# Filler products of TensorE ahead of the gate units in a streamed mixture-of-experts layer

### What does this kernel compute?

```python
D_MODEL, SEQ, DEC_BATCH = 2048, 256, 8
N_EXPERTS, D_EXPERT, TOP_K = 32, 512, 2

def grouped_experts(x, e_idx, gate, w_gate, w_up, w_down):
    ...
    def expert_block(args):
        xblk, e = args
        return (jax.nn.silu(xblk @ w_gate[e]) * (xblk @ w_up[e])) @ w_down[e]

    yb = lax.map(expert_block, (xb, block_e)).reshape(n_slots, d) * slot_w[:, None]
    return jax.ops.segment_sum(yb, slot_tok, num_segments=n_tok + 1)[:n_tok]
```

### What does the change do?

Behind the wait for the expert's transposed rows and ahead of the first unit of the gate products, eight products of 128 columns are put on TensorE, for j = 1, 2 and 3 of each group. They write bank 7, and nothing reads them.

```diff
@@ -1073,6 +1073,7 @@
                         next_rows(j)
                     else:
                         pe.wait_ge(xe_ready, 2 * e + 2)
+                        keep_busy(8)
                         unit_products(j, "g", 0)
                         if j == 1:
                             pe.wait_ge(hidden_ready, e)
```

### What does the profiler show before the change?

One profiled execution on the slowest core, in us unless ns is written; L12 is line 12 of the kernel. 1 busy time (PEld: TensorE's weight loads), 2 busy tenths in 40 slices (PEclk: granted clock), 3 DMA queues, 4 the chain that ended last, 5 costly groups with the idle time before them and its releaser, 6 DMA issues.

```text
span 1443.1 us, 19987 instructions
## 1 busy us (share of the span) xinstructions
PE 1259.4 (87%) x8413; PEld 650.8 (45%) x8413; DVE 450.6 (31%) x887; ACT 223.4 (15%) x465; POOL 49.5 (3%) x36
## 2 busy tenths in 40 slices
PE   9999999999999998997787778787888777778777
PEld 7888888888788862222222122122222122122222
DVE  4322128674211043322321421232232232133132
ACT  3111232312000042110111011011001001011101
POOL 0000003141000001000000000000000000000000
PEclk9999999999999999998999998899899999899999
DMA  9965443659298349999999999999999999999997
GB/s 342 348 224 182 138 132 121 214 195 357 84 348 337 117 183 427 433 428 429 432 431 434 430 432 431 430 434 431 435 430 432 431 430 434 431 434 425 429 428 295
DMA packets 97601, 503.61 MB, mean 349 GB/s; under 512 B 5166, under 2 KB 75494, under 8 KB 81046
## 3 DMA queue, kind: packets, MB, share of 16 engines
q1 hardware_dynamic: 89746, 494.33, 84.4%
q10 hardware_dynamic: 7508, 8.06, 1.6%
q0 software_dynamic: 304, 0.61, 0.2%
HBM read 496.42 MB, written 6.59 MB: 349 GB/s over the span
## 4 chain that ended last, share of the span: by engine, by line
PE 55%; DMA 41%; DVE 2%; ACT 1%; issue 1%; SPq 1%; ACTq 0%; DVEq 0%
PE bank L695 30%; DMA ring<-in_w_gate 16%; DMA ring<-in_w_up 13%; DMA ring<-in_w_down 10%; PE bank L969 9%; PE bank L1009 4%; PE bank L909 2%; PE bank L1027 2%; DMA ring<-in_w_in 1%; PE bank L1024 1%; PE bank L1046 1%; DVE xa L1811 1%; PE bank L1040 1%; PE bank L986 0%; PE bank L786 0%
## 5 line engine op out<-in xcount | busy, mean ns | idle before, releaser
L969 PE MATMUL bank<-ring,bc 128*32 128x512 f32 x2048 | 272.3, 666 | 91.8 <-DMA ring<-in_w_gate 59.8
L695 PE MATMUL bank<-bc,ring 128*128 128x264 f32 x1536 | 350.9, 387 | 1.7 <-ACT cat L1177 1.3
L695 PEld LDWEIGHTS bank<-bc,ring 128*128 128x128 f32 x1536 | 288.1, 190 | 52.2 <-issue 2.3
L1811 DVE TENSOR_TENSOR xa<-xa,bank 128x512 f32<-128x512 f32 x192 | 119.8, 683 | 242.9 <-PE bank L1027 195.4
L969 PEld LDWEIGHTS bank<-ring,bc 128*32 128x32 f32 x2048 | 63.6, 118 | 268.1 <-issue 192.2
L695 PE MATMUL bank<-cat,ring 128*128 128x264 f32 x512 | 116.0, 387 | 0.0
L695 PEld LDWEIGHTS bank<-cat,ring 128*128 128x128 f32 x512 | 96.6, 190 | 19.0 <-issue 2.9
L1825 DVE COPY bc<-bank 128x512 f32<-128x512 f32 x32 | 22.1, 692 | 213.3 <-PE bank L969 213.3
L1009 PE MATMUL bank<-ring,cat 128*32 128x512 f32 x488 | 66.6, 666 | 20.0 <-DMA ring<-in_w_down 19.4
L909 PE MATMUL bank<-cat,bc 128*32 128x512 f32 x512 | 61.4, 597 | 13.5 <-DVE xa L1811 13.5
L1009 PE MATMUL bank<-ring,xa 128*32 128x512 f32 x512 | 61.4, 597 | 6.5 <-DVE bc L1828 3.3
(11 more groups left out here) (290 smaller groups left out, 986.3 us busy)
## 6 DMA issues: line engine op xcount, KB each, us to landing
ring<-in_w_gate SPq DMA_DIRECT2D x24, 4096.0 KB, 31.1
ring<-in_w_up SPq DMA_DIRECT2D x24, 4096.0 KB, 31.2
ring<-in_w_down SPq DMA_DIRECT2D x24, 4096.0 KB, 32.6
ring<-in_w_in SPq DMA_DIRECT2D x23, 2048.0 KB, 14.2
ring<-in_w_up SPq DMA_DIRECT2D x16, 2048.0 KB, 21.8
ring<-in_w_gate SPq DMA_DIRECT2D x15, 2048.0 KB, 30.1
ring<-in_w_down SPq DMA_DIRECT2D x13, 2048.0 KB, 29.8
ring<-in_w_out SPq DMA_DIRECT2D x8, 2048.0 KB, 16.6
```

The lines of the kernel that those rows point to most:

```text
L695: m = pe.matmul(bank[n % 3][:, 0:T], w[:, k, (i % TPU) * P:(i % TPU + 1) * P], src[:, k, :], start=n_k == 0, stop=n_k == KT - 1)
L969: m = pe.matmul(bank[b][c * C:(c + 1) * C, :], xeT[j % 2][:, k, :], w[:, x, :], start=i == 0 and x < 4, stop=i == 1 and x >= 4, skip_group ...
L1811: V.tensor_tensor(xa[:, t, cols], xa[:, t, cols], bank[to[n]][:, :], ALU.add).then_inc(mix_added, 1)
```

### How long did it take before?

| | |
|---|---|
| time, median of 3 runs | 1445.27 us (1444.51 to 1445.62) |
| the profiled execution, its own time | 1444.9 us |
| its span, first to last instruction | 1443.1 us |
| mean granted TensorE clock | 0.959 of full speed |
| TensorE matmul busy | 1259.4 us, 87% of the span |
| VectorE, ScalarE busy | 450.6 us, 223.4 us |
| moved by DMA | 503.61 MB, mean 349 GB/s |
| the chain that ended last | TensorE 55%, DMA 41% |

### Faster or slower?

Change in run time: +0.23%.

| | before | with the fillers |
|---|---|---|
| median, 14 runs each | 1444.51 us | 1448.19 us |
| lowest to highest | 1444.0 to 1445.73 | 1447.31 to 1449.42 |
| the profiled execution, its span | 1444.9, 1443.1 us | 1447.77, 1445.9 us |
| mean granted TensorE clock | 0.959 | 0.973 |

The ratio is 1.0023, with a 95% interval of 1.0016 to 1.0031: the change costs 3.7 us by the medians (1448.19 - 1444.51), and 2.3 to 4.5 us by the interval.

A forecast was written before the change was run, and what follows sets the result against it. The prediction took the last weight landing TensorE waits for (last expert's gate weights, 1395.38 us), plus what follows, as the bound. 1445.3 - 1.7 = 1443.6 us, put at 1443.8 us since the low clock may only move; range 1442.3 to 1446.1 us.

The forecast's parts named there:

- The step that failed: From the first expert group on, the weight stream at 432 GB/s sets the pace; fillers on TensorE hide behind it.
- The forecast's start: Time of the kernel before the change, 1445.3 us, from which the forecast took its gain of 1.7 us.
- The clock step: Last expert's first gate unit: a filler ahead holds the clock up, 3.58 us becomes 1.85; two chances in three.
- The tail term: From the last expert's gate weights, landing at 1395.38 us, to the end: 1.7 us saved by the higher clock.
- The filler's price: Eight 128-column products take about 1.72 us at full clock; they fit the 2.88 us idle ahead of the last expert.
- The rival named: Last expert: clock falls during the filler, which takes 3.4 us; the gate unit stays slow: 1445.9 us, no separate chance.

### Why was the prediction wrong?

The forecast was 1443.8 us, between 1442.3 and 1446.1, by a gain of up to 1.7 us from the clock in the tail. Measured were 1448.19 us, 3.7 us above before (ratio 1.0023, 1.0016 to 1.0031).

**The main cause.** The kernel loses its time in the first expert group, where two fillers, 4.1 us together, put off the next load of the weight stream and cost 3.3 us of the stream. With the fillers of the first group alone it took 3.7 us more than before; with those of the seven later groups alone, and TensorE's program kept at its length, 0.25 us more (ratio 1.0001). In the first group TensorE doesn't wait for weights, and SyncE's next loads wait until it has used up slots of the ring. The fillers of the second and third expert (2.02 and 2.05 us) put off one of these issues by 4.1 us, counted from the start of the group. The queues had loads in reserve for some 0.8 us of that time, and ran dry: in the two stretches of 4 us from 568 us on, the DMA engines moved 139 and 365 GB/s, where they had moved 438 and 406. From there to the last weights the stream is full, so what it loses here arrives late at the end: TensorE's first gate unit of the last expert starts at 1398.21 us in place of 1395.38 us, and 3.7 us later if both are counted from the start of the first group. With the two fillers twice as long the stream lost 6.9 us and the kernel took 7.9 us more; with one filler only, behind that load, it took 0.5 us more, which can't be told from nothing.

**The step that failed** is the first: "From the first expert group on, the stream of expert weights sets the pace [...] What it loses there to a low clock, or spends on fillers, hides behind the stream." Before the change the stream was indeed full from the first group on, and with it it stays so in the later groups. A full stream doesn't show that it has loads in reserve. The row read for it was of 1200 to 1300 us, and the change acts at 547 and 567 us as well, where TensorE was what the stream's next loads waited for. The trace of before had it to be read: no wait ahead of TensorE's products from 563 to 567 us, and a load issued within 0.1 us of the end of the products that set its slot free. The forecast's start, 1445.3 us, was the median of three runs and 0.8 us above that of fourteen; this makes the miss smaller, not larger.

**The clock step.** The prediction gave two chances in three that a filler ahead of the last expert's first gate unit keeps the clock up, and that came true: the unit took 1.92 us with it, in place of 3.58 us, and the mean granted clock rose from 0.959 to 0.973. It read the 0.83 of the 10 us around that unit as half of the stretch at the low level (1.2 of 2.4 GHz). It is a third, but nearly the whole unit: from 1395.4 to 1398.9 us the granted clock was 0.52. Fillers can themselves meet the low level: in the run with the later groups' fillers alone and the program's length kept, the granted clock was 0.50 from 1392.8 to 1394.0 us, the eight products took 2.86 us in place of 2.05, and the gate unit followed without a pause.

**The tail term** was 1.7 us, and it is nothing that can be measured. The prediction took the gate weights' landing at 1395.38 us for the last that TensorE waits for, since no later wait showed. Two further landings lay just ahead of TensorE's use of them. Once the first unit was quicker, the second gate unit waited 0.91 us and the second up unit 0.58 us for DMA. The second up unit starts when its weights land, 14.77 us after the landing for the first gate unit; before the change it started 14.76 us after that landing, so there was nothing to gain up to it. The run with the fillers of the later groups alone, with the loop's place kept, agrees: its last up unit waits 0.58 us for DMA and starts 875.0 us after the first gate unit of the first group, against 874.7 us before. The forecast also went below its own weights: two chances in three of 1.7 us, taken from 1445.3 us, give 1444.2 us and not 1443.8.

**The filler's price** was put at 1.72 us from a quarter of the 512-column products, and measured 2.02 to 2.05 us at the full clock. Ahead of the last expert it fitted into the wait, as was said: 0.89 us of the wait were left behind it, where 1.2 us were forecast. The error has no part in the outcome.

**The rival named** (the clock falls during the last filler, and the kernel takes 1445.9 us) was not what happened; the last group's filler took 2.05 us, at a granted clock of 1.00.

### What carries over to other kernels?

Whether work on an engine hides behind a full transfer stream is decided by how many loads are in reserve at each place where the work is put, and the thinnest place counts: read when each load is issued and what sets its slot free, above all in the first pass after a change of phase, where the ring isn't yet filled ahead. Before a gain in the tail is summed, look for landings that lie just before TensorE's use of them: without a wait in the trace they still bound the gain. And compare experiments that add or drop instructions in front of a loop with the instruction queue's packets beside them.

### What did the runs show of the hardware?

With the same loop, 24 products fewer in front of it, TensorE's loop over the groups fetched its instructions anew in each pass: nine packets, 0.15 MB, in a stretch of 120 us, with gaps of up to 5.5 us ahead of its products and 33.1 us of such waits in all; the kernel took 10.8 us more than before. The time grew by a third of these waits only, as they in part took the place of others: TensorE waited 2.9 us for the up weights from 600 to 1400 us, where with the tiny products in front it waited 31.0 us. With 24 tiny products put in front instead, there were no packets in that stretch and the time was that of before. The stream's own data fell from 51.84 to 51.48 MB in the 120 us (0.7%), more than the 0.15 MB of the packets. How the 10.8 us come about is not shown beyond this. The length of the loop counts too: the kernel before has its loop at the same place as the slow one, shorter by the fillers' products, and it fetched nothing.

The Trainium skill's page "Runtime: NRT & Kernel Launch", section "Instruction fetch mechanics", says that TensorE's instruction memory holds 128 KiB and is refilled in blocks of 16 KiB. The trace agrees in what can be seen: 0.15 MB in nine packets is some 16 KB each, and nine such blocks are more than 128 KiB together. The same section of the Trainium skill says that a taken branch to a target outside the current window of two pages forces a fetch of the target's page. In the run that lost 10.8 us the fetches came in each pass, but the loop of the kernel before, shorter by 24 products, went through its passes from 760 to 1240 us without one packet. By a window of two pages, 32 KiB, its branch back would have fetched too, if the loop is nearly as long as the one that took nine blocks; here the measurement decides, and the loop's instructions stayed at hand from pass to pass. Where the loops begin and end against the blocks is not shown.
